# A hybrid attention and pooling block: order of the token sums, of Pool's weight sums and of the last pair's PSUM banks

## The edit

Token sums: the second sum goes to `s4f` instead of `s3f`, the sum that waits for the stored rows (`a11`, into `s2f`) comes after the third sum, and the difference reads `s4f`. Pool: in each turn the sums of a pair's weights come right behind the cosines and ahead of the sums of `tq`; the loads for the next pair are issued at the end of the turn, and the pairs are taken one turn earlier. The 15 copies from `wa` to `wat` move from before the first half's attention to its end, behind the loads of the rows. Banks: the odd pairs use banks 5, 3, 4 in place of 3, 4, 5, the scores of the second half wait for all gates but the last pair's, and the wait for the last gate stands ahead of the first transposes. The cosines of the pairs stay on Pool.

```diff
         def s_bank(j, i):
-            return ps[:, 3 * (j % 2) + S_FACTORS[i][2], :]
+            return ps[:, (0, 1, 2, 5, 3, 4)[3 * (j % 2) + S_FACTORS[i][2]], :]
@@ Pool, turn j
                         gp.dma_start(tq[:, :, :], wq[:, j // 2, :, cols].rearrange("q p n -> p q n")).then_inc(t_in, 16)
-                    pair = PAIR0 + j - 2
-                    if h == 0 and PAIR0 <= pair < HT:
-                        if pair == PAIR0:
-                            pool.wait_ge(zm_step, 4)
-                        else:
-                            pool.wait_ge(ta_out, 16 * 4 * (pair - PAIR0))
-                        gp.dma_start(ta_q[:, :, :], wa[2 + 2 * pair].rearrange("p (q n) -> p q n", n=TB)).then_inc(ta_in, 16)
-                        gp.dma_start(ta_g[:, :, :], wa[3 + 2 * pair].rearrange("p (q n) -> p q n", n=TB)).then_inc(ta_in, 16)
                     if h == 0 or j + 1 < HT:
                         times_cos((1 + HT) * h + 1 + j)
-                    if h == 0:
-                        b11, b12, b21, b22 = (tq[:, q, :] for q in range(4))
-                        pool.wait_ge(t_in, 16 * (j + 1))
-                        for i, (o, a, b) in enumerate(((b11, b12, b11), (b12, b22, b12), (b22, b22, b11), (b21, b21, b22))):
-                            gp.tensor_tensor(o, a, b, ALU.subtract).then_inc(t_step, 1)
-                            pool.wait_ge(t_step, 4 * j + i + 1)
-                        gp.dma_start(wt[:, j // 2, :, cols].rearrange("q p n -> p q n"), tq[:, :, :]).then_inc(wt_out, 16)
+                    pair = PAIR0 + j - 1
                     if h == 0 and PAIR0 <= pair < HT:
                         b12, b22, b11, b21 = (part[:, q, :] for part in (ta_g, ta_q) for q in range(2))
                         pool.wait_ge(ta_in, 32 * (pair - PAIR0 + 1))
...
                         for prod, part in ((5, b11), (7, b12), (6, b22), (4, b21)):
                             gp.dma_start(wat_at(pair, prod), part).then_inc(ta_out, 16)
 
-                if h == 0:
-                    for j in range(PAIR0, HT):
-                        for prod, tile, rows_half in ((1, 2 + 2 * j, 0), (2, 2 + 2 * j, 1), (3, 3 + 2 * j, 1)):
-                            gp.dma_start(wat_at(j, prod), wa[tile, :, rows_half * TB:rows_half * TB + TB]).then_inc(wat_out, 16)
+                    if h == 0:
+                        b11, b12, b21, b22 = (tq[:, q, :] for q in range(4))
+                        pool.wait_ge(t_in, 16 * (j + 1))
+                        for i, (o, a, b) in enumerate(((b11, b12, b11), (b12, b22, b12), (b22, b22, b11), (b21, b21, b22))):
+                            gp.tensor_tensor(o, a, b, ALU.subtract).then_inc(t_step, 1)
+                            pool.wait_ge(t_step, 4 * j + i + 1)
+                        gp.dma_start(wt[:, j // 2, :, cols].rearrange("q p n -> p q n"), tq[:, :, :]).then_inc(wt_out, 16)
+                    pair = PAIR0 + j
+                    if h == 0 and pair < HT:
+                        if pair == PAIR0:
+                            pool.wait_ge(zm_step, 4)
+                        else:
+                            pool.wait_ge(ta_out, 16 * 4 * (pair - PAIR0))
+                        gp.dma_start(ta_q[:, :, :], wa[2 + 2 * pair].rearrange("p (q n) -> p q n", n=TB)).then_inc(ta_in, 16)
+                        gp.dma_start(ta_g[:, :, :], wa[3 + 2 * pair].rearrange("p (q n) -> p q n", n=TB)).then_inc(ta_in, 16)
                 pool.wait_ge(rot_done, (1 + HT) * (h + 1))
@@ Pool, end of the first half, behind the loads of the rows
+                if h == 0:
+                    for j in range(PAIR0, HT):
+                        for prod, tile, rows_half in ((1, 2 + 2 * j, 0), (2, 2 + 2 * j, 1), (3, 3 + 2 * j, 1)):
+                            gp.dma_start(wat_at(j, prod), wa[tile, :, rows_half * TB:rows_half * TB + TB]).then_inc(wat_out, 16)
@@ VectorE
-                def s_sums_first():
+                def a22():
                     dve.wait_ge(z_t, NTT * HALVES)
                     q_f(1, 1, s1f)
+                def a11():
                     dve.wait_ge(out_done[1], 16 * TPG * h)
-                    q_f(1, 0, s3f)
+                    q_f(0, 0, s2f)
                 s_sums = [
-                    s_sums_first,
-                    lambda: q_op(2, s1f, s3f, s1f, ALU.add),
-                    lambda: q_f(0, 0, s2f),
-                    lambda: q_op(4, s3f, s2f, s3f, ALU.subtract),
+                    a22,
+                    lambda: q_f(1, 0, s4f),
+                    lambda: q_op(2, s1f, s4f, s1f, ALU.add),
+                    a11,
+                    lambda: q_op(4, s3f, s2f, s4f, ALU.subtract),
...
-                    SUMS = [((0, 1), (2,)), ((3, 4, 5), (6,)), ((7, 8), ())]
+                    SUMS = [((0, 1, 2), (3,)), ((4, 5, 6), (7,)), ((8, 9), ())]
@@ TensorE, before attention
                     for tb in range(NTB):
-                        pe.wait_ge(pb_free[tb], FREES * h + HT + CREDIT)
+                        pe.wait_ge(pb_free[tb], FREES * h + HT - 1 + CREDIT)
                 scores(NCH * h, 0)
...
                         def bank_free(tb, ahead=0):
+                            if h > 0 and g == 0 and sub == 0 and not ahead:
+                                return
...
+                        if h > 0 and g == 0 and sub == 0:
+                            for tb in range(NTB):
+                                pe.wait_ge(pb_free[tb], FREES * h + HT + CREDIT)
                         pe.wait_ge(p_ready, 2 * n + 2)
                         pe.wait_ge(o_gate, n + CREDIT)
                         transposes(1)
```

## What the kernel has to compute

```python
def rms_norm(x, gain):
    return x * rsqrt(mean(x * x, axis=-1) + EPS) * gain

h = concat([meta_tokens, x])                     # 16 meta tokens + 2048 tokens, 1024 wide, float32
z = rms_norm(h, norm_gain)
q, k, v, g_attn, u_pool, g_pool = split(z @ w_in, [1024, 128, 128, 1024, 1024, 1024])
q, k = partial_rotary(q), partial_rotary(k)      # 16 query heads, 2 key/value heads of 64
o_attn = chunked_window_attention(q, k, v)       # chunk of 64: own chunk, the one before, 16 meta tokens, sinks
o_pool = (trailing_mean(u_pool, windows 2/4/8/16) - u_pool) @ w_pool * pool_scale
h = h + concat([silu(g_attn) * o_attn, silu(g_pool) * o_pool]) @ w_out
y = rms_norm(h, final_norm_gain)[16:]
```

## Where the time went without the edit

| what | value |
|---|---|
| median of 3 runs | 1256.6 us (1256.35 to 1261.47) |
| profiled execution: time, span | 1262.42 us, 1260.6 us |
| granted TensorE clock, mean | 0.992 |
| TensorE busy | 1226.1 us, 97% |
| VectorE busy | 805.0 us, 64% |
| ScalarE busy | 582.4 us, 46% |
| Pool busy | 217.5 us, 17% |
| Pool's `times_cos` (L528) | 17 times, mean 3080 ns |
| granted clock 680 to 687 us / 717 to 721 us | 1.00 (32 matmuls in 7 us) / 0.50 (10 matmuls in 4 us) |
| granted clock 264 to 271 us / 866 to 868.6 us | 0.52 / 0.53 |
| 128x512 matmul at full / half clock, chain of waits | 0.23 us / 0.43 us |

### Its profile

One profiled execution on the slowest core, in us unless ns is written; L12 is line 12 of the kernel. 1 busy time (PEld: TensorE's weight loads), 2 busy tenths in 40 slices (PEclk: granted clock), 3 DMA queues, 4 the chain that ended last, 5 costly groups with the idle time before them and its releaser, 6 DMA issues.

```text
span 1260.6 us, 16678 instructions
## 1 busy us (share of the span) xinstructions
PE 1226.1 (97%) x6017; PEld 991.7 (79%) x6017; DVE 805.0 (64%) x1276; ACT 582.4 (46%) x1372; POOL 217.5 (17%) x242
## 2 busy tenths in 40 slices
PE   9999999989999999999999799998999999999997
PEld 9788887777777777788888688886777777788886
DVE  6644533456666657967776876655767666696757
ACT  6622222245555555444655234233555555543445
POOL 1145788730000000200011211110000000100000
PEclk9999999989999999999999899999999999999999
DMA  9524666651110111933254312337010111163324
GB/s 354 202 84 154 219 215 221 224 175 41 35 43 34 34 34 34 350 101 117 84 188 147 128 56 101 134 104 255 34 34 34 35 49 35 45 239 100 108 93 167
DMA packets 46319, 152.57 MB, mean 121 GB/s; under 512 B 4656, under 2 KB 8272, under 8 KB 46256
## 3 DMA queue, kind: packets, MB, share of 16 engines
q1 hardware_dynamic: 29328, 90.45, 20.9%
q0 software_dynamic: 16928, 61.25, 13.6%
HBM read 119.70 MB, written 35.91 MB: 123 GB/s over the span
## 4 chain that ended last, share of the span: by engine, by line
PE 78%; POOL 7%; DVE 5%; DMA 5%; issue 2%; ACT 2%; SPq 0%; DVEq 0%; ACTq 0%; POOLq 0%
PE ps L1419 12%; PE ps L1421 12%; PE ps L1420 12%; PE ps L1702 7%; PE ps L1703 7%; PE ps L1704 7%; POOL tq L587 3%; PE ps L1610 3%; DMA tq<-in_wq 3%; PE ps L1674 2%; PE ps L1652 2%; PE ps L1594 2%; PE ps L1596 2%; PE ps L1595 2%; POOL ta_g L594 1%
## 5 line engine op out<-in xcount | busy, mean ns | idle before, releaser
L1419 PE MATMUL ps<-zh,wsplit 128*128 128x512 f32 x912 | 362.0, 397 | 9.4 <-DVE gstage L1088 6.5
L1420 PE MATMUL ps<-zl,wsplit 128*128 128x512 f32 x912 | 357.3, 392 | 0.0
L1421 PE MATMUL ps<-zh,wsplit 128*128 128x512 f32 x912 | 357.2, 392 | 0.0
L986 DVE TENSOR_TENSOR wsplit<-wraw,wsplit 128x1024 fp32r<-128x1024 f32 (+1 forms) x132 | 178.9, 1355 | 123.5 <-ACT wsplit L656 93.9
L1419 PEld LDWEIGHTS ps<-zh,wsplit 128*128 128x128 f32 x912 | 172.7, 189 | 44.8 <-issue 7.2
L1421 PEld LDWEIGHTS ps<-zh,wsplit 128*128 128x128 f32 x912 | 172.4, 189 | 37.0
L1420 PEld LDWEIGHTS ps<-zl,wsplit 128*128 128x128 f32 x912 | 172.7, 189 | 34.4
L1702 PE MATMUL ps<-wsplit,gsh 128*128 128x512 f32 x448 | 174.6, 390 | 1.9 <-DVE gsl L1324 1.7
L1703 PE MATMUL ps<-wsplit,gsh 128*128 128x512 f32 x448 | 174.3, 389 | 0.0
L1704 PE MATMUL ps<-wsplit,gsl 128*128 128x512 f32 x440 | 171.2, 389 | 0.0
L656 ACT ACTIVATE wsplit<-wraw 128x1024 fp32r<-128x1024 f32 x112 | 119.5, 1067 | 93.1 <-PE ps L1704 70.9
(11 more groups left out here) (225 smaller groups left out, 1724.7 us busy)
## 6 DMA issues: line engine op xcount, KB each, us to landing
wraw<-wt SPq DMA_DIRECT2D x32, 512.0 KB, 3.2
wraw<-in_wa SPq DMA_DIRECT2D x26, 512.0 KB, 4.3
wraw<-in_wq SPq DMA_DIRECT2D x24, 512.0 KB, 3.5
wraw<-wat SPq DMA_DIRECT2D x17, 512.0 KB, 3.2
tq<-in_wq POOLq DMA_DIRECT2D x8, 1024.0 KB, 7.0
wt<-tq POOLq DMA_DIRECT2D x8, 1024.0 KB, 5.2
wraw<-wc SPq DMA_DIRECT2D x16, 512.0 KB, 3.3
wraw<-in_wb SPq DMA_DIRECT2D x16, 512.0 KB, 3.5
```

Source lines behind the costliest of these rows:

```text
L986: ve.tensor_tensor(wl[:, slot, 0:size], wraw[:, slot, 0:size], wh[:, slot, 0:size].bitcast(F32), ALU.subtract).then_inc(w_lo, 1)
L1419: te.matmul(ps[:, PB[bank], :], w_h, rhs_z(zh, tb, k), start=k == 0, stop=False)
L1420: te.matmul(ps[:, PB[bank], :], w_h, rhs_z(zl, tb, k), start=False, stop=False)
L1421: last = te.matmul(ps[:, PB[bank], :], w_l, rhs_z(zh, tb, k), start=False, stop=k == KT - 1)
```

## Expected

TensorE, busy 97% of the span, was taken to bound the kernel. The terms -6.7 - 5 - 2 + 3.7 summed to -10 us, 1246.6 us; predicted 1247 us, between 1239 and 1254 us.

## Measured

Change in run time: -0.28%.

The changed kernel takes 1255.06 us (median of 18 runs, 1253.35 to 1256.85) against 1258.97 us for the kernel before in the same comparison (median of 18 runs, 1253.79 to 1263.19). The ratio is 0.9972, 95% interval 0.9962 to 0.9983: 0.28% faster, some 3.5 to 4 us, where 10 us were forecast.

What follows compares the result with a forecast made beforehand.

Steps and rivals of the forecast that it cites:

- the price of Pool's new order: First half's pairs: Pool's sums and cosines follow its weight load; gate waits 6 us instead of 2.8 us, 3 to 4 us lost.
- The copies, forecast 5 us: Start of attention, first half: moving the 15 copies removes TensorE's 3.6 us wait and perhaps 2 us of half clock.
- The token sums, forecast 6.7 us: Start of second half: VectorE's 4.3 us wait for the store goes, and probably some 2.4 us of half clock on TensorE.
- The last pair's banks, forecast 2 us: Start of attention, second half: scores skip the last gate halves, saving 1.3 of 3.5 us, perhaps 2 us with the clock.
- The prediction's three gains: Start of second half 6.7 us, start of attention 5 us in the first half and 2 us in the second.
- The strongest way to the other side: Pool's turns: pair loads slow the store's landing, five turns grow 3 us or more, 1263 us; slower by over 0.5%: 0.05.

## Afterwards

### Why the direction was right and the size wrong

Forecast were 1247 us, between 1239 and 1254 us, a gain of 10 us. Measured were 1255.06 us, a gain of some 4 us (ratio 0.9972, interval 0.9962 to 0.9983).

- **Main cause.** The change gains at three places and loses at one, and the loss eats most of the gain. The changed kernel is 0.28% faster than before; with Pool's old turn put back and all else kept it is 1.0% faster (1244.4 us, ratio 0.9900). With the new turn kept and only the load of the weight tile moved behind the cosines it is 1.15% faster (1242.6 us, ratio 0.9885), 11 to 12 us below the changed kernel. What slows the changed kernel is therefore not the order of the sums as such, nor where the loads of the pair's weights stand. It is that each turn waits 4.0 to 4.8 us for the landing of its weight store before it multiplies the cosines, with nothing left to do in that time. The old turn had the pair's sums there.
- **The step that failed: the price of Pool's new order.** The prediction named the mechanism: the cosines and all sums now follow, in series, a load that waits for the store's landing. It estimated a turn of 23.5 us and gate waits of 6 us in place of 2.8 us, and put the loss at 3.7 us. Beside the other parts the order cost some 9 us (0.9972 / 0.9900 = 1.0073). In the profiled runs the gate waits grew by 8.3 - 0.9 = 7.4 us and the half clock lost 2.5 us, 9.9 us together. The estimate was off in three terms:
  - The gate waits are 8.3 us and not 6 us. A turn takes 24.6 us on average, 2.8 us more than the 21.8 us that TensorE needs for a pair, and this lateness adds up over five turns; the last wait alone is 4.39 us. Of the 1.1 us by which the turn is longer than estimated, about 0.4 us are in the landing: from the issue of the weight store to the next load the five turns average 6.0 us, against 5.55 us in the kernel before. The rest is in Pool's own operations, whose times vary from turn to turn (from the start of the cosines to the pair's first store 8.9 to 10.9 us). As the prediction does not list the durations behind its 23.5 us, it can't be split further.
  - The gate waits to compare with are 0.9 us and not 2.8 us. That is what the kernel with all other parts and the old turn has, and the other profiled runs with the old turn have 0.6 to 1.0 us. The 2.8 us came from one profiled run, which at 1262.42 us was slower than the median of 1258.97 us.
  - The half clock behind the longest wait was left out. The prediction counted it wherever a wait went away, but not where waits grew. Behind the 4.39 us the granted clock is 0.89 on average over 190 to 222 us, 7.0 us at 1.2 GHz. Some 5.3 us of them lie on work, which loses about 2.5 us, nearly as much as the copies' move saved at the start of attention (3 us).
- **The copies, forecast 5 us:** alone they win about 4 us (ratio 0.9967, interval 0.9953 to 0.9981). Pool's 7.8 us of issues ahead of attention were what TensorE waited for, and in their new place, beside the output projection, they cost nothing that a wait shows. The wait of 3.6 us on which the forecast rests was 1.4 and 1.9 us in two other profiled runs that keep the copies and the old turn, and the two terms of the forecast, 3.6 and 2 us, make 5.6 us and not 5 us.
- **The token sums, forecast 6.7 us:** alone they win about 4 us (ratio 0.9967, interval 0.9952 to 0.9982). The wait fell to 2.1 us as forecast, but it fell from 4.8 to 5.0 us in the three other profiled runs that keep the old sums, and only in the trace read for the prediction from 6.5 us. The half clock behind it, forecast as 13 matmuls and 2.4 us, is 11 matmuls and 2.3 us in that trace. It was counted in full, and in the changed kernel 8 matmuls at 0.41 to 0.43 us still follow the 2.1 us wait.
- **The last pair's banks, forecast 2 us:** alone they win 0.37% (interval 0.20 to 0.55%, 2.5 to 6.9 us), more than forecast. The wait fell by 1.2 us, as derived from the one pair of VectorE operations that the scores no longer wait for, and a half clock of 3.4 us stayed behind it; where the rest of the gain comes from is open.
- **The parts add up, but for the loss.** The three gains multiply to 0.9967 x 0.9967 x 0.9963 = 0.9897, and the kernel with all three and the old turn measured 0.9900. The new turn alone measured 1.0044 on the kernel before, 5.5 us, and 1.0073 beside the other parts; that a part of it disappears in the wait behind the copies fits the traces, but the two figures are not apart by more than their intervals. The prediction's three gains summed to 13.7 us, and 12 to 13 us were there. That this sum came out is partly luck: the token sums won about 2.5 us less than forecast and the banks about as much more.
- **The strongest way to the other side** named by the prediction was that the pair loads slow the landing of the store by 3 us a turn. From the store's issue to the next load it took 5.9 to 6.6 us with the pair loads behind the store and 4.9 to 5.6 us without them, about 1 us less on average. With the cosines ahead of the wait the pair loads did no harm: TensorE then had no wait in the pairs at all.

### What to carry to other kernels

When work is reordered on an engine that issues its own transfers, ask what now stands between an issue and the wait for its landing; if nothing does, the landing is added to every turn, and short work that another engine waits for belongs ahead of that wait. Compare the turn's length with the period of the engine that sets the pace: a turn 2.8 us too long shows no wait at first, as slack takes it up, and then one at each turn, the last of them long enough to cost TensorE its clock as well. A change of several parts that moves the time little is taken apart first: here three parts won 0.3% to 0.4% each while one lost 0.7%. And a forecast that adds up single waits needs them from more than one profiled run: here the waits of 6.5, 3.6 and 2.8 us were at most 5.0, 1.9 and 1.0 us in the other profiled runs that left those places as they were.

### What the runs showed of the hardware

- **Half clock does not follow from a wait's length alone.** A wait of 2.13 us at the start of the second half stands in the changed kernel (it ends at 713.3 us) and in the one with the cosines ahead of the load (it ends at 701.6 us). Windows of TensorE over 700 to 726 us, first the changed kernel, then the other:

```profile
700.00:726.00 26.00, 23.87 (x99) 0.93 0.29 96
```

```profile
700.00:726.00 26.00, 24.39 (x108) 1.00 0.25 81
```

  The first lost 1.8 us of work at 1.2 GHz (0.07 x 26 us), the second nothing. The Trainium skill, page "TensorE: Matmul & The Clock Gate", section "What's actually happening", says that the monitor runs free of the program, so that the same kernel shows different numbers of slow matmuls at its start. These windows lie in mid-run and come from two kernels, so they fit this without showing it. The longest gate wait says the same: over 190 to 222 us, around a wait of 4.39 us, the changed kernel had 7.0 us at 1.2 GHz, and the kernel with only Pool's new turn, around a wait of 4.42 us, had 3.2 us. A saving of half clock behind a short wait is thus to be counted as a chance, not as a sum.
- **Pool and VectorE hold each other up.** Timeline of the kernel after, Pool and then VectorE:

```profile
706.90 3.36 POOL L528 TENSOR_TENSOR rotsrc<-rotsrc,cos_t 128x1024 f32<-128x1024 f32 x1 [8.32 <-DVE swapped L1069]
```

```profile
707.93 3.42 DVE L987 TENSOR_TENSOR wsplit<-wraw,wsplit 128x1024 fp32r<-128x1024 f32 x1
...
715.84 1.21 DVE L987 TENSOR_TENSOR wsplit<-wraw,wsplit 128x1024 fp32r<-128x1024 f32 x1
```

  The same split takes 1.21 us alone and 3.42 us while the cosines run; it ends 1.1 us after them. That agrees with the Trainium skill, page "SBUF — State Buffer", section "SBUF: two separate sides": the two engines share a pair of ports under an exclusive lock, and the one that comes second is blocked for the whole instruction. In this kernel the rotation, the gate and so TensorE stand behind that split.
